# Attention of both query tiles as one pipeline of eight head pairs, its combination in two parts and the compressed rows through a ScalarE bank

## The chip, the core and the metric

The kernel runs on one core of a Trainium2 chip. The metric is the device time of one execution in microseconds; of a profile, the span from the first to the last instruction is given beside it. The core has TensorE (PE in the profile; PEld is its weight load), VectorE (DVE), ScalarE (ACT), GpSimd (POOL, idle here but for one instruction) and SyncE (SP), which issues nearly all DMAs.

## What is computed

Two layers over 256 tokens of width 1024, batch 1, all float32. Cut to what matters here:

```python
for l in range(2):
    mod = silu(c) @ ada_w[l] + ada_b[l]              # 6 modulation vectors
    sh1, sc1, g1, sh2, sc2, g2 = split(mod, 6)
    h = rmsnorm(x, norm1_g[l]) * (1 + sc1) + sh1
    p = h @ w_in[l]
    y_lru, y_cnv = rglru(p), conformer_conv(p)       # two short branches
    # attention: 8 heads of 64, 2 key/value groups, blocks of 128 queries
    pc = softmax(q @ kcmp.T)                         # over 15 compressed blocks
    o = gate0 * (pc @ vcmp) \
      + gate1 * (softmax(mask(q @ ks.T)) @ vs) \
      + gate2 * (softmax(mask(q @ kw.T)) @ vw)
    y = concat(rmsnorm(y_lru), rmsnorm(o), rmsnorm(y_cnv))
    x = x + g1 * (y @ w_out[l])
    x = x + g2 * hier_moe(rmsnorm(x) * (1 + sc2) + sh2)   # 16 experts, 2 per token
```

At 256 tokens every selected block and every window position is in reach, so both big branches are causal attention over 256 keys.

## The kernel before

Every engine has its instruction stream written out by hand, and semaphores join them. Results of TensorE go into eight PSUM banks. Banks 0 to 2 are handed round in turn to "ACT jobs" (drained by ScalarE), banks 3 to 5 to "DVE jobs" (drained by VectorE), and banks 6 and 7 (opsum) collect the products with the values. A job may be filled only when the job three before it in its own ring has been drained: act_job and dve_job wait for that count, act_free or dve_free, before the matmuls.

A layer goes: projections, conv and LRU branches, attention, output projection (L817), routing, eight expert pairs. Weights stream through a ring of six 2 MB slots in one fixed order; SyncE loads a slot when its last reader is done.

Attention works per tile t of 128 queries and per pair of heads. In the names of the trace, with the words used below:

- compressed scores: L495 on TensorE (hT<-bank L1260 on VectorE, the exponential L1102 on ScalarE), once a tile;
- scores of a pair: L509, against causal keys of both branches (128 columns a branch in tile 0, 256 in tile 1);
- maxima: VectorE adds the mask and takes row maxima of a pair, L1274 and L1187 (mx), and writes the scores to SBUF (xn);
- exponentials: ScalarE, L1110, four a pair; then the turned weights of the pair on TensorE, L524, copied to SBUF by ScalarE (even head, L915) and VectorE (odd head, L1292);
- values: L535, into opsum;
- compressed rows: L480, one matmul a tile, from the turned compressed weights (L516).

TensorE runs a tile as a pipeline of three stages: in step i scores of pair i, turned weights of pair i-1, values of pair i-2. With four pairs a tile this is six steps, and the next tile begins after the last.

Between them stand slices of modulation (L436, eight matmuls over one 2 MB slot): ada8 to ada11 in tile 0 of each layer, and in layer 0 also next0 to next3, the first two vectors of layer 1, in tile 1. mod_cols (L446, L1195, L1198) turns a modulation vector into columns.

VectorE combines the three branches: coefficients (L1233 to L1187, then L1237, which takes the compressed rows out of a DVE bank, weighted, to oatt), then combine (L1242, L1244 twice, and the sum of squares L1245). For tile 0 that falls in steps 0 and 1 of tile 1; for tile 1 after the last values. conv_rows (L1562, L1564) is unrelated work of the conv branch, placed in step 2 of tile 0.

After attention, out (L817) multiplies by w_out what is ready of both tiles. turn (L809) turns a tile's normalized attention rows when att_n says so.

## Time and profile before

| | us |
|---|---|
| median of 3 runs | 912.62 |
| lowest and highest | 909.53, 917.81 |
| profiled execution: device time | 909.78 |
| profiled execution: span | 908.0 |
| PE busy (MATMUL) in the span | 820.3 (90%) |
| DVE busy | 392.0 (43%) |
| ACT busy | 232.6 (26%) |

The profiled execution's own time is 1.8 us longer than its span and 2.8 us under the median. The attention of layer 0 lies from about 136.5 to 183.7 us of the span, that of layer 1 from 569.4 to 616.1. The first scores of a layer start the one, the first matmul of L817 ends it.

### The profile page before, as it was taken

The page shows a single profiled execution, that of the slowest core. Times are in us where ns is not written, and L with a number is a line of the kernel's source. Part 1 is how long each engine was busy: PE and PEld are TensorE (multiplying, and loading weights), DVE is VectorE, ACT ScalarE, POOL GpSimd, SP SyncE. Part 2 cuts the span into 40 slices and gives each one's busy share as a digit, 9 for nine tenths or more (in the row PEclk, how much of TensorE's full clock was granted, in tenths as well). Part 3 has the DMA queues.
Part 4 walks back from the last instruction along what each step waited for, and adds up shares of the span by engine and source line. Part 5 has one row for each costly group of instructions (what it writes and reads, how often), then busy time and mean ns, then how long its engine had stood idle before and what let it go on. Part 6 is the DMA issues. An engine that isn't in the chain of part 4 may idle for free.

```text
span 908.0 us, 14043 instructions
## 1 busy us (share of the span) xinstructions
PE 820.3 (90%) x5680; PEld 431.6 (48%) x5680; DVE 392.0 (43%) x1005; ACT 232.6 (26%) x521; POOL 0.5 (0%) x5
## 2 busy tenths in 40 slices
PE   3699989997999999998879999989799999999975
PEld 0387855544443444343348786554434344334331
DVE  0478455636532323332135845663553233333123
ACT  1421184604121111112031118550412111011103
POOL 0000000000000000000000000000000000000000
PEclk9899999998899999999989999989989999999998
DMA  9999579934499999999996557940449999999991
GB/s 332 387 384 303 186 275 388 407 136 186 177 422 420 421 420 420 421 420 421 411 387 237 202 186 244 405 186 1 185 157 420 422 420 422 420 420 420 419 373 70
DMA packets 77215, 293.54 MB, mean 323 GB/s; under 512 B 4308, under 2 KB 14676, under 8 KB 52568
## 3 DMA queue, kind: packets, MB, share of 16 engines
q1 hardware_dynamic: 76992, 292.01, 81.4%
q8 instruction: 49, 0.80, 0.4%
q10 hardware_dynamic: 152, 0.54, 0.2%
q14 instruction: 22, 0.18, 0.1%
HBM read 291.49 MB, written 1.05 MB: 322 GB/s over the span
## 4 chain that ended last, share of the span: by engine, by line
PE 80%; DVE 8%; ACT 6%; SPq 3%; issue 2%; DMA 2%; DVEq 0%; ACTq 0%
PE bank L595 25%; PE bank L619 13%; PE bank L390 12%; PE bank L817 6%; PE bank L548 4%; PE bank L636 4%; PE bank L436 3%; PE bank L559 2%; PE bank L400 2%; DMA ring<-w_in_in 2%; PE bank L535 2%; PE bank L509 1%; SPq L1738 1%; DVE xn L1274 1%; PE bank L607 1%
## 5 line engine op out<-in xcount | busy, mean ns | idle before, releaser
L595 PE MATMUL bank<-ring,arena 128*32 128x512 f32 x2048 | 226.6, 597 | 2.3 <-DVE arena L1187 2.3
L595 PEld LDWEIGHTS bank<-ring,arena 128*32 128x32 f32 x2048 | 65.8, 110 | 145.9 <-issue 145.6
L619 PE MATMUL bank<-ring,hidT 128*32 128x512 f32 x1024 | 114.9, 601 | 1.4 <-ACT hidT L994 1.4
L390 PE MATMUL bank<-hT,ring 128*128 128x256 f32 x512 | 114.3, 383 | 1.6 <-DMA ring<-w_in_in 1.6
L390 PEld LDWEIGHTS bank<-hT,ring 128*128 128x128 f32 x512 | 97.7, 192 | 20.5 <-issue 5.6
L436 PE MATMUL bank<-ring,scz 128*32 128x512 f32 x384 | 53.8, 684 | 20.1 <-DMA ring<-ada_w_in 20.1
L1335 DVE TENSOR_TENSOR arena<-bank,arena 128x512 f32<-128x512 f32 x16 | 11.1, 692 | 135.2 <-issue 85.8
L619 PEld LDWEIGHTS bank<-ring,hidT 128*32 128x32 f32 x1024 | 32.0, 111 | 71.8 <-issue 68.4
L1341 DVE SCALAR_TENSOR_TENSOR raw<-bank,wslot,grow 128x512 f32<-128x512 f32 x32 | 24.0, 751 | 92.6 <-PE bank L619 92.6
L1357 DVE TENSOR_TENSOR x<-bank,x 128x512 f32<-128x512 f32 x64 | 40.3, 685 | 49.7 <-PE bank L636 49.5
L817 PE MATMUL bank<-ring,yT 128*128 128x512 f32 x128 | 56.1, 593 | 2.0 <-DVE hT L1237 2.0
L636 PE MATMUL bank<-ysp,selT 128*128 128x512 f32 x128 | 38.5, 445 | 17.3 <-DVE ysp L1348 8.8
L1468 DVE SCALAR_TENSOR_TENSOR cacc<-vp,param,cacc 128x256 f32<-128x256 f32 x120 | 47.9, 480 | 0.1
L980 ACT ACTIVATE ysp<-raw 128x512 fp32r<-128x512 f32 x32 | 20.2, 630 | 95.9 <-DVE raw L1341 95.9
L966 ACT ACTIVATE xn<-bank 128x512 f32<-128x512 f32 x16 | 9.6, 598 | 136.3 <-PE bank L548 136.3
L636 PEld LDWEIGHTS bank<-ysp,selT 128*128 128x128 f32 x128 | 23.5, 202 | 38.8 <-issue 16.9
L988 ACT ACTIVATE arena<-bank 128x512 f32<-128x512 f32 x16 | 9.6, 598 | 123.9 <-PE bank L595 123.9
L817 PEld LDWEIGHTS bank<-ring,yT 128*128 128x128 f32 x128 | 23.8, 190 | 31.4 <-issue 27.7
L1110 ACT ACTIVATE xn<-xn,mx 128x128 f32<-128x128 f32 (+1 forms) x64 | 28.4, 445 | 25.2 <-DVE mx L1187 25.2
L436 PEld LDWEIGHTS bank<-ring,scz 128*32 128x32 f32 x384 | 11.6, 119 | 46.2 <-issue 33.3
L972 ACT ACTIVATE arena<-bank,cols,amul 128x128 f32<-128x128 f32 x64 | 24.1, 457 | 19.4 <-PE bank L559 19.4
L1187 DVE TENSOR_SCALAR arena<-bank,amul,cols 128x128 f32<-128x128 f32 x64 | 21.9, 405 | 12.6 <-PE bank L559 12.6
(247 smaller groups left out, 863.2 us busy)
## 6 DMA issues: line engine op xcount, KB each, us to landing
ring<-moe_w_gate_in SPq DMA_DIRECT2D x64, 1024.0 KB, 15.5
ring<-moe_w_up_in SPq DMA_DIRECT2D x64, 1024.0 KB, 16.8
ring<-moe_w_down_in SPq DMA_DIRECT2D x64, 1024.0 KB, 15.1
ring<-ada_w_in SPq DMA_DIRECT2D x24, 2048.0 KB, 15.2
ring<-w_in_in SPq DMA_DIRECT2D x8, 2048.0 KB, 19.0
ring<-w_out_in SPq DMA_DIRECT2D x4, 2048.0 KB, 20.1
ring<-cmp_k_w_in SPq DMA_DIRECT2D x2, 2048.0 KB, 16.1
ring<-cmp_v_w_in SPq DMA_DIRECT2D x2, 2048.0 KB, 11.6
```

What stands on the lines that cost most here:

```text
L390: last = mm(b[:, at + i * S:at + (i + 1) * S], w[:, k, c0 + i * P:c0 + (i + 1) * P], hT[:, k, :], start=(k == 0), stop=(k == KD - 1))
L436: last = mm(b[o:o + 32, :], scz[:, k, :], w[:, k, :], start=(k < 4), stop=(k >= 4))
L548: last = mm(b[:, :], sel[:, t, :], part[:, t, h * CH:(h + 1) * CH], start=(part is xnh and t == 0), stop=(part is xnl and t == TT - 1))
L595: last = mm(b[o:o + QUAD, :], xg[:, k, o:o + QUAD], w[j][:, (k % 4) * CH:(k % 4 + 1) * CH], start=(k == 0), stop=(k == KD - 1))
L619: last = mm(opsum[h][o:o + QUAD, :], hidT[i % 2][:, at:at + QUAD], w[c][:, j * D + h * CH:j * D + (h + 1) * CH], start=(m == 0 and j == 0) ...
L636: last = mm(b[:, :], selT[i % 2][:, t, :], ysp[:, part, h * CH:(h + 1) * CH], start=(part == 0), stop=(part == 1))
L817: last = mm(out[h, t][:, :], yT[:, k, t * P:(t + 1) * P], w[:, k, :], start=(k == 0), stop=(k == 5))
L972: last = A(xg[:, k, :], b[:, (k - 4) * P:(k - 3) * P], ACT.Identity, bias=cols[:, 2, k:k + 1], scale=amul[:, 1, k:k + 1])
L1110: last = A(seg, seg, ACT.Exp, bias=mx[:, h, 2 + ty:3 + ty], accum_out=sums[:, t, 1 + ty, h:h + 1])
L1341: step(V.scalar_tensor_tensor(ys[:, h * CH:(h + 1) * CH], opsum[h][:, :], wslot[:, 2:3], grow[:, h * CH:(h + 1) * CH], ALU.mult, ALU.mult) ...
L1357: step(V.tensor_tensor(dst, b[:, :], dst, ALU.add), "dve_free")
L1468: step(V.scalar_tensor_tensor(cacc[:, ct, :], vp[:, ct, j:j + S], cw[:, ct, j:j + 1], cacc[:, ct, :], ALU.mult, ALU.add), "conv_sum" if j ...
```

## The change

All pairs of a layer form one pipeline on TensorE, VectorE and ScalarE: ten steps i = 0 to 9, pair j of tile t at i = 4t + j. In a step the scores now stand ahead of the modulation slice. The compressed rows are a matmul of step 3 of the own tile and go to an ACT bank; ScalarE copies them unweighted to oatt. VectorE's combination is in two parts: weighted, two products out of opsum (otmp, and the new osum), in step 6 ahead of that step's maxima; and combine, which weights the compressed rows in SBUF and adds up, in step 7. The slice ada11 of layer 1 moves from tile 0 to pair 2 of tile 1.

```diff
         oatt = [hT[:, 2 * t:2 * t + 2, :].rearrange("p a b -> p (a b)") for t in range(TT)]
         otmp = hT[:, 6:8, :].rearrange("p a b -> p (a b)")
+        osum = arena[:, 2048:2560]
         scmp = hT[:, 4, 0:NH * NCMP]
...
         for l in range(L):
             for i in range(4):
-                SLICES[l, 0, 1 + i] = (l, 4 + i // 2, i % 2, l, "ada" + str(8 + i))
+                SLICES[(l, 0, 1 + i) if l < L - 1 or i < 3 else (l, 1, 3)] = (l, 4 + i // 2, i % 2, l, "ada" + str(8 + i))
                 if l < L - 1:
                     SLICES[l, 1, 1 + i] = (l + 1, i // 2, i % 2, l, "next" + str(i))
 
+        ORDER = {(l, t, i): SLICES[l, t, i + 1] for l in range(L) for t in range(TT) for i in range(4)
+                 if (l, t, i + 1) in SLICES}
...
             def compressed(l, t):
 
-                b = dve_job("ocmp", l, t)
+                b = act_job("ocmp", l, t)
                 wait_drained("pcT", l, t)
                 mm(b[:, :], pcT[0:NH * NCMP, :], vblk[:, :, :].rearrange("p a b -> p (a b)"),
-                   start=True, stop=True).then_inc(q["dve_full"], 1)
-
-            def attention(l, t):
+                   start=True, stop=True).then_inc(q["act_full"], 1)
...
+                for i in range(TT * NP + 2):
+                    t, j = divmod(i, NP)
+                    if i < TT * NP:
+                        if j == 0:
+                            compressed_scores(t)
+                        scores(t, j)
+                    if (l, t, j) in ORDER:
+                        modulation(*ORDER[l, t, j])
+                    if t == TT - 1 and j == 0:
                         mod_cols(l, 4)
-                    if 1 <= i <= NH // 2 and (l, t, i) in SLICES:
-                        modulation(*SLICES[l, t, i])
-                    if i < NH // 2:
...
-                    if i == 0 and t:
-                        compressed(l, t - 1)
-                    if i == 1:
+                    if j == 1 and t < TT:
                         b = act_job("pcT", l, t)
                         pe.wait_ge(q["cmp_p"], n("cmp_p"))
                         nc.tensor.transpose(b[0:NH * NCMP, 0:P], scmp, ident).then_inc(q["act_full"], 1)
-                    if 1 <= i <= NH // 2:
...
+                    if 1 <= i <= TT * NP:
+                        turned_weights(*divmod(i - 1, NP))
+                    if j == 3:
+                        compressed(l, t)
                     if i >= 2:
-                        for h in (2 * i - 4, 2 * i - 3):
...
-                            last.then_inc(q["pT_read"], 1)
+                        values(*divmod(i - 2, NP))
...
-                for t in range(TT):
-                    attention(l, t)
-                compressed(l, TT - 1)
+                attention(l)
...
-                for t in range(TT):
-                    w = (t + 1) * P
-                    act.wait_ge(q["cmp_s"], n("cmp_s"))
-                    A(scmp, scmp, ACT.Exp, scale=HD ** -0.5).then_inc(q["cmp_p"], 1)
-                    for i in range(NH // 2 + 1):
-                        if (l, t, i) in SLICES:
-                            modulation(*SLICES[l, t, i])
-                        for h in (2 * i, 2 * i + 1) if i < NH // 2 else ():
...
-                        if i == 1:
-                            evac(pcT[0:NH * NCMP, :], P, NH * NCMP)
-                        if i >= 1:
...
+                for i in range(TT * NH // 2 + 1):
+                    t, j = divmod(i, NH // 2)
+                    if j == 0 and t < TT:
+                        act.wait_ge(q["cmp_s"], n("cmp_s"))
+                        A(scmp, scmp, ACT.Exp, scale=HD ** -0.5).then_inc(q["cmp_p"], 1)
+                    for h in (2 * j, 2 * j + 1) if t < TT else ():
+                        act.wait_ge(q["s_ready"], n("s_ready"))
...
+                    if (l, t, j) in ORDER:
+                        modulation(*ORDER[l, t, j])
+                    if j == 1 and t < TT:
+                        evac(pcT[0:NH * NCMP, :], P, NH * NCMP)
+                    if i >= 1:
+                        t, j = divmod(i - 1, NH // 2)
+                        h = (l * TT + t) * NH + 2 * j
+                        if h >= 4:
+                            act.wait_ge(q["pT_read"], h - 3)
+                        evac(pT[h % 4][:, 0:2 * (t + 1) * P], 2 * (t + 1) * P)
+                    if i % (NH // 2) == 3:
+                        evac(oatt[i // (NH // 2)])
...
-                b = full()
-                do(V.tensor_tensor(heads(oatt[t]), heads(b[:, :]), weight(t, 0), ALU.mult), "dve_free")
-
-            def combine(t):
-
-                for j in range(2):
-                    do(V.tensor_tensor(heads(otmp), heads(opsum[j][:, :]), weight(t, 1 + j), ALU.mult),
-                       "o_free" if j else "dve_steps")
-                    do(V.tensor_tensor(oatt[t], oatt[t], otmp, ALU.add))
+
+            def weighted(t):
+
+                do(V.tensor_tensor(heads(otmp), heads(opsum[0][:, :]), weight(t, 1), ALU.mult))
+                do(V.tensor_tensor(heads(osum), heads(opsum[1][:, :]), weight(t, 2), ALU.mult), "o_free")
+
+            def combine(l, t):
+
+                wait_drained("ocmp", l, t)
+                do(V.tensor_tensor(heads(oatt[t]), heads(oatt[t]), weight(t, 0), ALU.mult))
+                do(V.tensor_tensor(oatt[t], oatt[t], otmp, ALU.add))
+                do(V.tensor_tensor(oatt[t], oatt[t], osum, ALU.add))
...
+                for i in range(TT * NP + 1):
+                    t, j = divmod(i, NP)
+                    if i < TT * NP:
+                        if j == 0:
+                            compressed_scores(t)
+                        if t and j == 2:
+                            coefficients(l, t - 1)
+                            weighted(t - 1)
+                        maxima(t, j)
+                    if t == TT - 1 and j == 0:
+                        mod_cols(l, 3)
+                    if j == 1 and t < TT:
                         vec.wait_ge(q["cmp_p"], l * TT + t + 1)
                         do(V.tensor_reduce(sums[:, t, 0, :], sc3, X, ALU.add))
                     if i >= 1:
-                        h = (l * TT + t) * NH + 2 * i - 1
+                        u, k = divmod(i - 1, NP)
+                        h = (l * TT + u) * NH + 2 * k + 1
                         b = full()
                         if h >= 4:
                             vec.wait_ge(q["pT_read"], h - 3)
-                        do(V.tensor_copy(pT[h % 4][:, 0:2 * w], b[:, 0:2 * w]), "dve_free")
+                        do(V.tensor_copy(pT[h % 4][:, 0:2 * (u + 1) * P], b[:, 0:2 * (u + 1) * P]), "dve_free")
                     if i == 2:
                         between()
-                    if i == 1 and t:
-                        combine(t - 1)
+                    if t and j == 3:
+                        combine(l, t - 1)
+
...
-                combine(TT - 1)
+                weighted(TT - 1)
+                combine(l, TT - 1)
```

The three order listings below are of layer 1. First TensorE (L495 and L500 compressed scores, L446 columns of a modulation vector, L509 scores, L480 and L483 compressed rows, L524 and L521 turned weights, L535 and L534 values), where tile 1 begins. Before:

```order
L535 MATMUL bank<-vwin,arena 128x64
L495 MATMUL bank<-kcmp,raw 128x15 [waits dve_free]
L495 MATMUL bank<-kcmp,raw 128x15 x3
L495 MATMUL bank<-kcmp,raw 128x15 [waits dve_free]
L495 MATMUL bank<-kcmp,raw 128x15 x3
L446 MATMUL bank<-const,acc 128x128 [waits dve_free,act_free]
L446 MATMUL bank<-const,acc 128x128 x3
L446 MATMUL bank<-const,acc 128x128 [waits dve_free]
L446 MATMUL bank<-const,acc 128x128 x3
L509 MATMUL bank<-kcat,raw 128x512 [waits dve_free]
L509 MATMUL bank<-kcat,raw 128x512
L480 MATMUL bank<-vp,hT 128x512 [waits act_free,dve_free]
```

The same place now:

```order
L521 MATMUL bank<-const,xn 128x128
L483 MATMUL bank<-vp,hT 128x512 [waits act_free]
L534 MATMUL bank<-vslc,arena 128x64 [waits act_free]
L534 MATMUL bank<-vwin,arena 128x64
L534 MATMUL bank<-vslc,arena 128x64 [waits dve_free]
L534 MATMUL bank<-vwin,arena 128x64
L500 MATMUL bank<-kcmp,raw 128x15 [waits dve_free]
L500 MATMUL bank<-kcmp,raw 128x15 x3
L500 MATMUL bank<-kcmp,raw 128x15 [waits dve_free]
L500 MATMUL bank<-kcmp,raw 128x15 x3
L509 MATMUL bank<-kcat,raw 128x512 [waits dve_free]
L509 MATMUL bank<-kcat,raw 128x512
```

The compressed scores of tile 1 used to stand behind the last values of tile 0, with the columns between them and the first scores. Now two steps of tile 0 are still to come behind them.

TensorE at the end of attention, before:

```order
L535 MATMUL bank<-vslc,arena 128x64 [waits act_free]
L535 MATMUL bank<-vslc,arena 128x64
L535 MATMUL bank<-vwin,arena 128x64 x2
L535 MATMUL bank<-vslc,arena 128x64 [waits dve_free]
L535 MATMUL bank<-vslc,arena 128x64
L535 MATMUL bank<-vwin,arena 128x64 x2
L480 MATMUL bank<-vp,hT 128x512 [waits act_free,dve_free]
L817 MATMUL bank<-ring,yT 128x512 [waits act_free,y_ready,dve_free,loaded4]
```

and now:

```order
L534 MATMUL bank<-vslc,arena 128x64 [waits act_free]
L534 MATMUL bank<-vslc,arena 128x64
L534 MATMUL bank<-vwin,arena 128x64 x2
L534 MATMUL bank<-vslc,arena 128x64 [waits dve_free]
L534 MATMUL bank<-vslc,arena 128x64
L534 MATMUL bank<-vwin,arena 128x64 x2
L835 MATMUL bank<-ring,yT 128x512 [waits act_free,y_ready,dve_free,loaded4]
```

The compressed rows, a DVE bank's matmul, stood between the last values and the output projection; they have left this place.

VectorE in tile 1 (L1274 and L1303 with ISA are the maxima, L1292 and L1332 the copy of turned weights). Before, steps 1 and 2:

```order
L1286 TENSOR_REDUCE sums<-hT 128x8 [waits cmp_p,s_ready]
L1292 COPY arena<-bank 128x512 [waits pT_read,dve_full,dve_steps]
L1242 TENSOR_TENSOR hT<-bank,coef 128x512 [waits dve_free]
L1244 TENSOR_TENSOR hT<-hT 128x512 [waits dve_steps]
L1242 TENSOR_TENSOR hT<-bank,coef 128x512 [waits dve_steps]
L1244 TENSOR_TENSOR hT<-hT 128x512 [waits o_free]
L1245 ISA hT,astat<-hT 128x512 [waits dve_steps]
L1245 ISA astat 128x1
L1274 ISA xn,mx<-bank,const 128x256 [waits act_full,dve_full,att_ss]
```

and now, the end of step 5 and the first of step 6:

```order
L1332 COPY arena<-bank 128x512 [waits pT_read,dve_full,dve_steps]
L1254 RECIPROCAL coef<-sums 128x24 [waits pT_read,dve_free]
L1255 TENSOR_TENSOR coef<-coef,gates 128x24 [waits dve_steps]
L1208 TENSOR_SCALAR coef<-coef,const 128x8 [waits dve_steps]
L1260 TENSOR_TENSOR hT<-bank,coef 128x512 [waits dve_steps]
L1261 TENSOR_TENSOR arena<-bank,coef 128x512 [waits dve_steps]
L1303 ISA xn,mx<-bank,const 128x256 [waits act_full,dve_full,o_free]
```

The full combination stood between the maxima of pair 1 and those of pair 2. Now coefficients and the two products out of opsum stand there, and the rest stands behind the copy of step 7.

## Rows read from the trace of the kernel before

**Rows 1.** Busy time by stretch: us, each engine's busy us, PEclk (TensorE's granted clock), DMA share, GB/s

```profile
590.00:593.40 3.40, 3.21 (x6) 0.83 (x6) 1.61 (x9) 0.45 (x2) 0.00 (x0) 0.57 1.01 422
603.60:607.00 3.40, 2.66 (x7) 1.19 (x8) 1.94 (x9) 2.40 (x9) 0.00 (x0) 0.58 0.00 0
155.00:183.70 28.70, 27.17 (x202) 16.08 (x202) 18.60 (x67) 14.57 (x44) 0.00 (x0) 1.00 1.04 405
588.00:616.00 28.00, 22.98 (x137) 15.29 (x135) 18.57 (x67) 12.52 (x40) 0.00 (x0) 0.88 0.44 183
```

**Rows 2.** TensorE's timeline, layer 1, tile 1: start, us, line, operands; brackets: idle before, releaser

```profile
590.19 1.85 PE L509 MATMUL bank<-kcat,raw 64*128 64x512 f32 x4 [0.22 <-DVE cols L1195]
591.97 2.06 PE L480 MATMUL bank<-vp,hT 120*128 120x512 f32 x2
...
597.63 1.13 PE L509 MATMUL bank<-kcat,raw 64*128 64x512 f32 x4 [1.26 <-DVE mx L1274]
...
600.96 0.66 PE L535 MATMUL bank<-vslc,arena 128*128 128x64 f32 x4 [1.18 <-DVE hT L1242]
...
604.34 2.08 PE L509 MATMUL bank<-kcat,raw 64*128 64x512 f32 x4 [1.38 <-DVE mx L1274]
606.35 1.65 PE L524 MATMUL bank<-const,xn 128*128 128x128 f32 x8
...
616.05 7.11 PE L817 MATMUL bank<-ring,yT 128*128 128x512 f32 x16 [1.00 <-DVE hT L1237]
...
630.29 0.60 PE L809 MATMUL bank<-const,hT 128*128 128x128 f32 x4
```

**Rows 3.** TensorE's timeline, layer 0, tile 1

```profile
157.24 1.13 PE L509 MATMUL bank<-kcat,raw 64*128 64x512 f32 x4 [0.22 <-DVE cols L1195]
158.30 1.12 PE L480 MATMUL bank<-vp,hT 120*128 120x512 f32 x2
...
167.73 0.66 PE L535 MATMUL bank<-vslc,arena 128*128 128x64 f32 x4 [0.33 <-DVE hT L1242]
...
171.51 1.13 PE L509 MATMUL bank<-kcat,raw 64*128 64x512 f32 x4
172.57 1.09 PE L524 MATMUL bank<-const,xn 128*128 128x128 f32 x8
173.50 0.56 PE L535 MATMUL bank<-vslc,arena 128*128 128x64 f32 x4
...
175.33 1.92 PE L436 MATMUL bank<-ring,scz 128*32 128x512 f32 x16
...
183.72 6.68 PE L817 MATMUL bank<-ring,yT 128*128 128x512 f32 x15 [1.01 <-DVE hT L1237]
```

**Rows 4.** VectorE's timeline, layer 1, same columns

```profile
579.53 1.75 DVE L1562 RECIPROCAL yT<-yT 128x256 f32<-128x256 f32 x1
...
592.10 0.43 DVE L1274 CUSTOM_DVE_ANT_0 xn<-bank,const 128x256 f32<-128x256 f32 x1 [1.65 <-PE bank L509]
...
594.13 0.30 DVE L1233 RECIPROCAL coef<-sums 128x24 f32<-128x24 f32 x1
...
594.96 0.69 DVE L1237 TENSOR_TENSOR hT<-bank,coef 128x512 f32<-128x512 f32 x1
...
598.76 0.69 DVE L1242 TENSOR_TENSOR hT<-bank,coef 128x512 f32<-128x512 f32 x1
...
602.40 0.42 DVE L1274 CUSTOM_DVE_ANT_0 xn<-bank,const 128x256 f32<-128x256 f32 x1
...
628.53 0.48 DVE L1187 TENSOR_SCALAR hT<-hT,astat 128x512 f32<-128x512 f32 x1
```

**Rows 5.** Groups on ScalarE, attention of layer 1: count, busy us, mean ns, idle before

```profile
L1110 ACT ACTIVATE xn<-xn,mx 128x256 f32<-128x256 f32 x16 | 8.0, 500 | 9.9 <-DVE mx L1187 9.9
```

**Rows 6.** DMA issues of one ring slot each at 143.9 and 151.8: us to landing

```profile
ring<-ada_w_in SPq DMA_DIRECT2D x1, 2048.0 KB, 16.7
...
ring<-w_out_in SPq DMA_DIRECT2D x1, 2048.0 KB, 19.6
```

More of the change, by code:

```diff
@@ L500, in attention, with compressed_scores @@
[L500 to L513 removed]
+                def compressed_scores(t):
+                    for par in range(2):
+                        b = dve_job("scmp", l, t, par)
+                        for h in range(par, NH, 2):
+                            qh, o, g = query(t, h)
+                            last = mm(b[:, h * 16:h * 16 + NCMP], qh, kcmp[o:o + HD, g * NCMP:(g + 1) * NCMP],
+                                      start=True, stop=True)
+                        last.then_inc(q["dve_full"], 1)
@@ new lines, in values @@
+                def values(t, i):
+                    nb = t + 1
+                    for h in (2 * i, 2 * i + 1):
+                        if h == 0 and (l or t):
+                            pe.wait_ge(q["o_free"], n("o_free"))
+                        wait_drained("pT", (l * TT + t) * NH + h)
+                        for ty in range(2):
+                            for kb in range(nb):
+                                last = mm(opsum[ty][:, h * HD:(h + 1) * HD],
+                                          pT[h % 4][:, (ty * nb + kb) * P:(ty * nb + kb + 1) * P],
+                                          V[ty][:, kb, (h // GQA) * HD:(h // GQA + 1) * HD],
+                                          start=(kb == 0), stop=(kb == nb - 1))
+                        last.then_inc(q["pT_read"], 1)
@@ L1565, in conv_rows @@
                                                   ALU.mult, ALU.mult), "y_ready" if ct else "dve_steps")
-                for t in range(TT):
-                    attention(l, t, between=conv_rows if t == 0 else lambda: None)
+                attention(l, between=conv_rows)
                 def attention_columns(t):
```

103 lines of the change are left out of this document (40 added, 63 removed).

## The prediction

> **What bounds the kernel now.** I read the cores' view first, then the chain of work that ended last, then TensorE's timeline through both attentions, and last the waits of VectorE and ScalarE there. The chain lies on TensorE for most of the span, so a microsecond is worth something only where TensorE sits idle or runs slowly. The stretches of the second tiles show where that is [rows 1]. In layer 0 TensorE is busy 27.17 of 28.70 us at full clock: its four modulation slices fill what the attention leaves open. In layer 1 nothing fills it: 22.98 of 28.00 us busy, mean clock 0.88, and two stretches of 3.4 us at about 0.57, that is mostly at the lower of the two levels, 1.2 GHz instead of 2.4.
>
> The timeline of layer 1 names the waits [rows 2]: 0.22 us before the scores of pair 0, 1.26 before those of pair 2 and 1.38 before those of pair 3 (a VectorE bank not yet drained by the maxima), 1.18 before the first values (the combination of tile 0 still reads opsum), and 1.00 before the output projection (the compressed rows not yet taken out of their DVE bank). Together 5.04 us. The same places in layer 0 show 0.22, 0.33 and 1.01, together 1.56 us [rows 3].
>
> The lower clock shows in four groups of layer 1, against the same group at full clock in layer 0 [rows 2, 3]: scores 1.85 against 1.13, compressed rows 2.06 against 1.12, scores 2.08 against 1.13, turned weights 1.65 against 1.09. The excess is 0.72 + 0.94 + 0.95 + 0.56 = 3.17 us; the first of the two stretches is 1.66 of it, the second 1.51.
>
> **The change, part by part.** TensorE's work is not changed by one instruction in count; all that can be gained is the 5.04 + 1.56 us of waits and the 3.17 us of low clock, together 9.77 us.
>
> The pipeline over the tile boundary. Price of a step of tile 1 on TensorE at full clock, from starts in [rows 3]: scores 172.57 - 171.51 = 1.06, turned weights 173.50 - 172.57 = 0.93, values 175.33 - 173.50 = 1.83, together 3.82 us; a modulation slice 1.92. VectorE needs for a pair the maxima, 594.13 - 592.10 = 2.03 [rows 4], and one copy of 0.69 like its other passes of 512 columns, 2.7 us. ScalarE needs four exponentials of 0.50 [rows 5] and a copy of like size, under 3 us. So in steady steps of tile 1 TensorE is the slowest of the three even without a slice, and its waits in layer 1 come from where the pipeline is emptied and from what VectorE is given between maxima. Before, that was coefficients and L1237 between pairs 0 and 1 (594.96 - 594.13 = 0.83, and 0.72) and the whole combination between pairs 1 and 2 (602.40 - 598.76 = 3.64 us) [rows 4].
>
> I walked layer 1 step by step with these durations, each instruction starting at the latest of its engine, its operands and its bank, and set the start equal to that of before. The places that matter:
> - Step 3, the first without a slice now. conv_rows has just held VectorE (1.75 us for its reciprocal alone [rows 4]), so the maxima of pair 3 are late. TensorE has the turned weights of pair 2, the compressed rows and the values of pair 1 in front of the compressed scores of tile 1, some 2.5 us, and comes out even.
> - Step 4. Compressed scores, scores, then the columns of vector 4 and the turned weights of pair 3, each in a DVE bank drained by the maxima of pair 4, which only just began. I find two waits, 0.4 and 0.2 us; rounded down to 0.5 us for both, as each ends with a bank that the maxima free in steps of about 0.4 us (first row of 592.10 [rows 4]).
> - Step 6. Coefficients and weighted, 0.83 + 2 x 0.72 = 2.3 us, hold the maxima of pair 6. TensorE has in that time the moved slice of 1.92 us, turned weights of pair 5 and values of pair 4. The opsum it needs for these values is free 1 us or so earlier than it arrives. The turned weights of pair 6 in step 7 then wait for nothing, by a margin of 0.2 us.
> - Steps 7 and 8. combine is four passes of 0.72, 2.9 us, and the copy of the last turned weights stands behind it. The last values arrive within 0.1 us of that copy's end.
>
> So of 5.04 + 3.17 = 8.21 us in layer 1 some 0.5 comes back: gain 7.7. The slice itself costs its 1.92 us in either place. Its slot is read about 11 us later, so the second half of the first pair's w_up is loaded later, but the DMA share there is 0.02 to 0.00 after 602 us in the windows, as in the second of [rows 1]: the queue has nothing else to do until the output projection ends.
>
> Layer 0: all three waits stand at places that are dissolved, and TensorE has 1.92 us more in every step to cover VectorE. Gain 1.56. Slices are read up to 3.7 us earlier, so their landings have to be looked at: the slot issued at 143.9 lands 16.7 us later, at 160.6, and out1, issued at 151.8, 19.6 later, at 171.4 [rows 6]. The one is read at 175.3 before [rows 3] and would be at 171.8; out1 is read in the second half of the first group of L817, some 3.5 us behind its start at 183.7 [rows 3], and would be 1.6 us earlier. Hidden, by over 11 us.
>
> The compressed rows through ScalarE. VectorE makes as many passes for a tile as before, six. ScalarE gets one copy of 512 columns a tile; it has 9.9 us of waits for the maxima alone in tile 1 [rows 5], so that is covered. What decides is that the output projection's third DVE bank no longer waits for L1237: the 1.00 and 1.01 us counted above. The price is in tile 1's combination behind attention: weighting the compressed rows now comes after the turn of tile 0, 0.72 us later. The normalization of tile 1 started at 628.53 and lasted 0.48, the turn began at 630.29 [rows 2, 4]: 1.28 us of slack, 0.56 left. Hidden.
>
> Sum: 7.7 + 1.56 = 9.3 us (9.26). From the profiled execution's 909.78 that makes 900.5; it lay 2.84 us under the median, so the median goes from 912.62 to **903.3 us**. That is 1.02% faster; 1%, 9.1 us, is about what a measurement of this kernel can tell from no change, and I am right at it.
>
> The clock is the weak term. The first scores of pair 0 in layer 1 fell into the low stretch after a wait of only 0.22 us, and in layer 0 the same instructions with the same 0.22 us stayed at full clock [rows 1 to 3]. So filling the gaps makes the low stretches rarer, and no row says that they vanish.
>
> The Trainium skill (TensorE: Matmul & The Clock Gate, section "HAM oscillation — how this bites in real kernels") asks for a TensorE that is kept from idling so that its clock stays up. By that rule both low stretches of layer 1 go, as in the sum. The two 0.22 us waits above, with different clocks behind them, agree with it only in part; the other reading is the first rival.
>
> **The rivals.**
> - The clock drops again. The steps 3 to 5 of layer 1 have no slice any more and two small waits, and its density is no higher than that ahead of the drop at 590. One stretch costs 1.66 us by the first of the two above: 905.0; two, 906.6. For it: the drop after 0.22 us. Against: all of layer 0's second tile at 1.00.
> - VectorE becomes the late one. The margins of 0.2 us in step 7 and 0.1 in step 8 are thinner than my walk is exact. If coefficients and weighted fall on the path of pair 6 with their full 2.3 us, as the old combination did on pair 2, the result is 905.6. For it: the old waits all had VectorE as releaser. Against: TensorE has 1.9 us of slice just there in layer 1 and in every step in layer 0.
> - The end stays. If something else is late at the output projection (a copy by ScalarE, y_ready), 1.0 us a layer comes back: 905.3. Also the case of a change that does less than it says.
> - Slower: the low clock is held through the attention of layer 1. A stretch of 3.4 us costs 1.66, so the gain of 9.3 is used up after 5.6 of them, 19 us at 1.2 GHz. If it held from the first scores to the output projection, 38 us or 11 stretches, the cost is 18 us: 921. For it: nothing but the two short drops. Against: in no part of either attention does a drop outlast one stretch.
>
> **How the numbers follow.** Forecast 0.48; clock drops once or twice more 0.25; VectorE late 0.15; the end stays 0.05; slower 0.03; 0.04 for what I do not see, either way. The three middle cases give 905 to 907, and with two of them at once 909. On the other side the low stretch at the very start of each attention could shift by luck: a step like it costs 1.5 to 1.7 us in each layer, 900.0 at best, and the median of three runs is itself loose by some us (909.53 to 917.81). Range 897.5 to 910.0. Faster by over 1%: the forecast itself stands 0.2 us beyond the bound, but a median that a high third run had not pulled up makes the measured gain no smaller, so nearly all of the forecast's half and a little of the rest, 0.5. Within 1%: 0.46. Slower by over 1%: 0.04.
>
> **What would show it.** In the trace after: between the last values and the output projection no wait (before 1.0 us in both layers). The attention of layer 1 takes 38.9 us instead of 46.6, that of layer 0 45.6 instead of 47.2. In layer 1, granted clock 1.00 from step 1 on; the wait before the first values of tile 1 gone; two short waits for DVE banks in step 4. The prediction is wrong if a wait for the maxima of pair 6 or for the copy of step 8 of over 0.5 us shows, if low stretches stand in the attention of layer 1 behind its first 4 us, or if the gain of attention is given back in routing or in the expert pairs, whose length I took as unchanged.

## Result and the profile after

The changed kernel takes 899.06 us (median of 4 runs, 895.90 to 902.23), the kernel before in the same session 911.92 (4 runs, 909.53 to 917.81). The ratio is 0.9839, 95% interval 0.9800 to 0.9877: faster by 1.6%, some 14.7 us, where I had forecast 9.3 us and 903.3. (The ratio isn't the quotient of the two medians, which is 0.9859 or 12.9 us; with four runs a side that lies within the interval.) The time lies inside the range, but the gain is clearly over the 1% at which I had put it. The span of the profiled execution is 894.1 us against 908.0.

To see where the 13.9 us of the two spans lie I cut each at four events: the first scores of either layer and the first output-projection matmul of either layer.

| us | before | after | gain | forecast |
|---|---|---|---|---|
| start to scores of layer 0 | 136.54 | 137.22 | -0.68 | 0 |
| attention of layer 0 | 47.18 | 44.25 | 2.93 | 1.56 |
| from there to scores of layer 1 | 385.72 | 384.10 | 1.62 | 0 |
| attention of layer 1 | 46.61 | 39.21 | 7.40 | 7.7 |
| from there to the end | 291.91 | 289.33 | 2.58 | 0 |

TensorE's timeline after, layer 1, the lines that answer to [rows 2]: L500 are the compressed scores of tile 1, L449 the columns, L521 turned weights, L483 compressed rows, L534 values, L835 the output projection.

```profile
565.57 1.22 PE L509 MATMUL bank<-kcat,raw 64*128 64x256 f32 x4 [1.58 <-DVE hT L1287]
566.73 3.64 PE L439 MATMUL bank<-ring,scz 128*32 128x512 f32 x16
...
580.89 1.81 PE L500 MATMUL bank<-kcmp,raw 64*128 64x15 f32 x16 [0.19 <-DVE mx L1303]
582.65 1.13 PE L509 MATMUL bank<-kcat,raw 64*128 64x512 f32 x4
583.71 0.71 PE L449 MATMUL bank<-const,acc 128*128 128x128 f32 x4
584.71 0.71 PE L449 MATMUL bank<-const,acc 128*128 128x128 f32 x4 [0.29 <-DVE mx L1303]
...
590.13 1.13 PE L509 MATMUL bank<-kcat,raw 64*128 64x512 f32 x4
591.19 1.92 PE L439 MATMUL bank<-ring,scz 128*32 128x512 f32 x16
...
595.80 1.13 PE L509 MATMUL bank<-kcat,raw 64*128 64x512 f32 x4
...
604.34 0.61 PE L534 MATMUL bank<-vwin,arena 128*128 128x64 f32 x4
604.78 1.51 PE L835 MATMUL bank<-ring,yT 128*128 128x512 f32 x3
```

All four scores of tile 1 take 1.13 us, the five waits of [rows 2] are gone, and two short ones have come in step 4, 0.19 + 0.29 = 0.48 us. Between the last values and the output projection nothing is left. The same by stretches, in the columns of [rows 1]: the start of layer 1's attention, the rest of it, and the second part of layer 0's.

```profile
565.60:570.10 4.50, 4.50 (x20) 1.07 (x20) 2.00 (x13) 1.95 (x9) 0.00 (x0) 0.50 1.05 387
576.00:604.80 28.80, 28.14 (x210) 21.20 (x206) 22.44 (x79) 17.90 (x61) 0.00 (x0) 1.00 0.74 296
152.00:181.50 29.50, 29.50 (x234) 19.66 (x232) 18.43 (x69) 18.07 (x57) 0.00 (x0) 1.00 1.04 401
```

In layer 1 TensorE is busy 28.14 of 28.80 us at full clock, where it was 22.98 of 28.00 at 0.88 [rows 1]; in layer 0 it has no idle time. In layer 1 only the very start of attention is at the lower clock (0.50); layer 0 has such a start too, in both kernels. VectorE at the place of the split combination, columns as in [rows 4]:

```profile
592.09 0.69 DVE L1260 TENSOR_TENSOR hT<-bank,coef 128x512 f32<-128x512 f32 x1
592.82 0.69 DVE L1261 TENSOR_TENSOR arena<-bank,coef 128x512 f32<-128x512 f32 x1
593.54 0.42 DVE L1303 CUSTOM_DVE_ANT_0 xn<-bank,const 128x256 f32<-128x256 f32 x1
...
599.81 0.69 DVE L1266 TENSOR_TENSOR hT<-hT,coef 128x512 f32<-128x512 f32 x1
...
602.73 0.69 DVE L1332 COPY arena<-bank 128x512 f32<-128x512 f32 x1
...
617.96 0.49 DVE L1208 TENSOR_SCALAR hT<-hT,astat 128x512 f32<-128x512 f32 x1
```

weighted ends at 593.51, the first values of tile 1 start at 593.97: the wait of 1.18 us there is now a slack of 0.46. The last copy of turned weights ends at 603.42, the values that read it start at 603.00 with the even head and at 603.89 with the odd one. The normalization ends at 618.45 and the turn starts at 619.01: 0.56 us of slack, as forecast.

### The profile page after: what moved, and what is told of

It reads as the page before. It is cut to its first block, busy times and chain, and to the rows that moved or that the text cites. A ratio compares the mean times of both kernels' runs of the same rounds, so it can differ in the third digit from the quotient of the medians.

```text
span 894.1 us, 14047 instructions
## 1 busy us (share of the span) xinstructions
PE 811.3 (91%) x5680; PEld 428.6 (48%) x5680; DVE 391.7 (44%) x1005; ACT 233.9 (26%) x525; POOL 0.5 (0%) x5
## 3 DMA queue, kind: packets, MB, share of 16 engines
q1 hardware_dynamic: 76992, 292.01, 82.9%
HBM read 291.49 MB, written 1.05 MB: 327 GB/s over the span
## 4 chain that ended last, share of the span: by engine, by line
PE 82%; ACT 6%; DVE 5%; SPq 3%; issue 2%; DMA 2%; DVEq 0%; ACTq 0%
PE bank L615 25%; PE bank L639 13%; PE bank L393 13%; PE bank L835 6%; PE bank L568 4%; PE bank L656 4%; PE bank L439 3%; PE bank L534 2%; PE bank L579 2%; PE bank L403 2%; DMA ring<-w_in_in 2%; PE bank L509 2%; SPq L1779 1%; PE bank L521 1%; PE bank L627 1%
## 5 line engine op out<-in xcount | busy, mean ns | idle before, releaser
L835 PE MATMUL bank<-ring,yT 128*128 128x512 f32 x128 | 56.0, 593 | 0.0
L835 PEld LDWEIGHTS bank<-ring,yT 128*128 128x128 f32 x128 | 23.9, 190 | 27.7 <-issue 27.7
```

The lines of the kernel that those rows point to most:

```text
L835: last = mm(out[h, t][:, :], yT[:, k, t * P:(t + 1) * P], w[:, k, :], start=(k == 0), stop=(k == 5))
```

## The experiments

**Is the gain real, and how far does one profile speak for a kernel?** The same two files again, five rounds and three.

> The changed kernel unchanged, for a second profile and more runs. Of the 13.9 us by which the span fell, 10.3 lie in the two attentions (2.9 and 7.4) and 3.5 outside them. Theory A: those 3.5 are chance, since they stand where TensorE's low-clock stretches fell differently in the two profiled executions. Then this profile shows the two attentions at 44.2 and 39.2 us again (within 0.5 us), while the parts between and behind them move by 1 to 4 us, and the ratio over five rounds lies nearer to a gain of 11 us (0.988) than to 14.7. Rival B: the change itself shortens what lies outside (the order in which the engines enter the later stages). Then the outside parts repeat within 0.3 us and the ratio stays at 0.984.

> The kernel before, unchanged, for a second profile. Theory A: attention again 47.2 us in layer 0 and 46 to 47.5 in layer 1, the parts outside differ from the first profile by 1 to 4 us with the places of the low-clock stretches. Rival B: all parts repeat within 0.3 us. Ratio 1.00 within 0.004 by both.

Measured: the changed kernel 898.06 us (6 runs, 894.94 to 901.79), ratio 0.9833 (0.9792 to 0.9873); the kernel before against itself 912.39 us, ratio 1.0000 (0.9967 to 1.0032). So the gain stands, and it stays at the 0.984 of rival B, while the profile moves outside attention as theory A said (293.47 us behind it instead of 289.33). But the second profile of before differs from the first in one place of attention, the scores of pair 0 in tile 1 of layer 0:

```profile
159.65 1.77 PE L509 MATMUL bank<-kcat,raw 64*128 64x512 f32 x4 [0.22 <-DVE cols L1195]
161.35 2.07 PE L480 MATMUL bank<-vp,hT 120*128 120x512 f32 x2
```

They took 1.13 and 1.12 us in the profile that I had [rows 3]. Its window 159 to 163 us has a granted clock of 0.63, and attention lasts 49.37 us instead of 47.18. Was that the exception or the rule? Four more profiles:

> A third profile of the kernel before. Open: layer 0's attention was 47.18 us in the first profile of before and 49.37 in the second, where a low-clock stretch stood at the start of tile 1 (the scores at 1.77, the compressed rows at 2.07). Theory D: the emptied boundary between the tiles brings such a stretch in some executions, so this profile shows 47.2 or 49.4 and nothing between; rival: the second profile was an exception.

> A fourth profile of the kernel before, for the same count: layer 0's attention 47.2 or 49.4 us.

> A fifth profile of the kernel before. Runs of it lie near 910 to 912 and near 915 to 918. Theory: the upper group has one to three more low-clock stretches in the attentions and around them; if this execution is of that group, its attentions together are over 97 us (so far 93.8, 96.0, 95.4, 96.0).

> A third profile of the changed kernel. Theory D: with no emptied boundary, no low-clock stretch stands in layer 0's attention behind its first 5 us, and the attentions take 44.2 and 39.2 us a third time. Rival: the low stretches are as likely in the changed kernel, and one shows in one of three profiles.

All profiles of the two kernels by the same cuts:

| us | attention 0 | between | attention 1 | rest | span |
|---|---|---|---|---|---|
| before, first | 47.18 | 385.72 | 46.61 | 291.91 | 908.0 |
| before, again | 49.37 | 384.83 | 46.59 | 292.01 | 911.1 |
| before, third | 49.46 | 385.12 | 45.97 | 291.96 | 909.3 |
| before, fourth | 49.39 | 384.74 | 46.60 | 291.97 | 909.7 |
| before, fifth | 47.22 | 384.56 | 46.83 | 292.78 | 907.5 |
| after, first | 44.25 | 384.10 | 39.21 | 289.33 | 894.1 |
| after, again | 44.28 | 384.77 | 39.14 | 293.47 | 897.9 |
| after, third | 44.85 | 385.94 | 39.29 | 289.81 | 896.5 |
| after, fourth | 44.99 | 384.88 | 39.18 | 293.51 | 899.8 |

Three of five profiles of before have the low stretch in layer 0. In layer 1 of before the one at the scores of pair 0 stands in three of five as well, not all the same ones, and the one at the scores of pair 3 in all five. Of the four profiles of after none has a low stretch in layer 0 behind its first 6 us, but the third has one in layer 1, where the short waits of step 4 are:

```profile
581.88 1.81 PE L500 MATMUL bank<-kcmp,raw 64*128 64x15 f32 x16 [0.19 <-DVE mx L1303]
583.64 1.13 PE L509 MATMUL bank<-kcat,raw 64*128 64x512 f32 x4
584.70 2.12 PE L449 MATMUL bank<-const,acc 128*128 128x128 f32 x8
```

```profile
585.00:588.70 3.70, 3.62 (x20) 3.22 (x18) 2.70 (x14) 2.38 (x9) 0.00 (x0) 0.54 1.02 425
```

From the columns to the scores of pair 5 it took 588.88 - 584.70 = 4.18 us there and 586.93 - 583.71 = 3.22 in the first profile of after, 0.96 more. That the attention of 39.29 us doesn't show it is luck: its start was 0.6 us shorter. The low stretch at the start of an attention comes in two sizes, 4.1 or 4.7 us from the first scores to the second, in both kernels and both layers.

The means are 48.52 and 44.59, 46.52 and 39.21: attention gives 3.9 + 7.3 = 11.2 us. The parts outside differ by 0.1 and 0.6 us in the mean, so I put the 1.62 and 2.58 us of the first pair down to chance: the instructions there are the same, and the rest of after alone ranges over 4.2 us.

**What is each part of the change worth?** First the pipeline emptied between the tiles again, in all three engines, with the split combination, the ScalarE bank and the moved slice kept (coefficients and weighted one pair earlier):

```diff
-                for i in range(TT * NP + 2):
-                    t, j = divmod(i, NP)
+                for t in range(TT):
+                    for j in range(NP + 2):
...
-                        if t and j == 2:
+                        if t and j == 1:
                             coefficients(l, t - 1)
                             weighted(t - 1)
```

> The changed kernel with the pipeline emptied between the tiles on all three engines, as it was; compressed rows through ScalarE, split combination (its first part ahead of the maxima of pair 1 of tile 1, its second behind the copy of step 3) and the moved slice stay. Theory (the waits at the boundary are the gain): layer 1's attention takes 3 to 4 us more than the changed kernel's 39.2, layer 0's 0.5 to 1 us more than 44.2, together 4 us, ratio to before 0.990. Rival (the split of the combination and the bank at the end are the gain, the boundary is hidden): under 1 us more in both layers together, ratio 0.984 to 0.986.

Measured: 910.08 us, ratio 0.9951 (0.9925 to 0.9977); attention 48.74 and 45.42 us. Against the changed kernel's first profile 4.5 and 6.2 us come back, more than the 0.5 to 1 and 3 to 4 expected. In layer 1:

```profile
585.89 0.41 PE L521 MATMUL bank<-const,xn 128*128 128x128 f32 x2 [1.40 <-ACT xn L1126]
586.66 0.41 PE L521 MATMUL bank<-const,xn 128*128 128x128 f32 x2 [0.36 <-ACT xn L1126]
...
596.49 1.86 PE L509 MATMUL bank<-kcat,raw 64*128 64x512 f32 x4 [0.33 <-DVE cols L1216]
601.00 1.13 PE L509 MATMUL bank<-kcat,raw 64*128 64x512 f32 x4 [1.52 <-DVE mx L1303]
```

```profile
587.80:598.00 10.20, 9.88 (x42) 6.82 (x40) 4.52 (x21) 2.41 (x9) 0.00 (x0) 0.50 0.82 340
```

The waits at the boundary are back, the one of the maxima too, and behind the first two TensorE runs at the lower clock without a break for 10.2 us, the longest low stretch in any attention here; layer 0 has one of 3.9 us. By the starts of its groups against those of the changed kernel the long one is worth an estimated 4.6 us of the 6.2. It isn't before's boundary to the letter: in layer 0 waits for a copy of ScalarE (0.71, 0.68 us) stand where before had none. Without the joined pipeline most of the gain is lost, by the clock as much as by the waits. It isn't enough alone:

```diff
                             weighted(t - 1)
+                            combine(l, t - 1)
...
-                    if t and j == 3:
-                        combine(l, t - 1)
```

> The changed kernel with the whole combination ahead of the maxima of pair 6: the second part, four passes of 0.72 us, moves from behind the copy of step 7 to where coefficients and the first part stand. Theory: 2.3 + 2.9 = 5.2 us of VectorE in one place are more than TensorE has in hand with one slice (1.92 us), so in layer 1 the scores of pair 7 and the turned weights of pair 6 wait 2 to 3 us: layer 1's attention 41.2 to 42.2 us instead of 39.2, layer 0's within 1 us of 44.2, ratio 0.987. Rival: the split is worth nothing, as VectorE catches up by the end of the pipeline: both layers within 0.3 us.

Measured: 907.76 us, ratio 0.9942 (0.9916 to 0.9969); attention 48.36 and 43.30 us, 4.1 more in each layer. One row per layer tells why:

```profile
603.25 2.08 PE L509 MATMUL bank<-kcat,raw 64*128 64x512 f32 x4 [2.52 <-DVE mx L1303]
```

The scores of pair 7 wait for maxima that stand behind the whole combination, and then run at the lower clock (layer 0: 1.57 us of wait, scores 2.04, though I had expected its slices to hide the combination; 0.6 us of its 4.1 is a longer low start). So the parts don't add up: without the split 8.2 us of attention come back, without the joining 10.7, and all of them together had gained 10.3 in the first pair. The slice in its old place, `SLICES[l, 0, 1 + i]` for all:

> The changed kernel with slice ada11 of layer 1 back in step 3 of tile 0. Theory from the prediction: VectorE's three long pieces in step 6 (coefficients and the two products out of opsum, 2.3 us) need the slice as cover there; without it the turned weights of pairs 6 and 7 wait 1 to 1.5 us, and the two waits of step 4 (0.19 and 0.29 in the trace) vanish, so layer 1's attention takes 39.7 to 40.5 us instead of 39.2. Rival: TensorE has enough in hand without it, layer 1 within 0.3 us of 39.2 or lower.

Measured: 898.25 us, ratio 0.9846 (0.9797 to 0.9896). Attention of layer 1 40.23 us, 1.0 more, from one wait:

```profile
595.50 0.66 PE L534 MATMUL bank<-vslc,arena 128*128 128x64 f32 x4 [1.28 <-DVE arena L1261]
```

That is the cover for coefficients and weighted which I had given the moved slice, though I had expected the waits at the turned weights and found this one at the first values, for opsum. In the timed runs this 1.0 us can't be told from nothing (0.9846 against 0.9833). Of the two waits of step 4 the one of 0.19 us went and the one of 0.29 stood as before, so a slice in step 3 hides only the first. Last the end alone, on the kernel before: compressed rows in a matmul of their own tile's step 3, an ACT bank, the copy by ScalarE, and the product in SBUF:

```diff
-                b = dve_job("ocmp", l, t)
+                b = act_job("ocmp", l, t)
...
+                    if i == 3:
+                        compressed(l, t)
...
+                        if i == 3:
+                            evac(oatt[t])
```

> The kernel before with one part of the change: the compressed rows are a matmul of step 3 of the own tile into an ACT bank, ScalarE copies them, VectorE weights them in SBUF. The wait ahead of the output projection (row: 1.01 us) goes. Theory C: a wait costs more than its idle row, because the matmuls beside it no longer run into each other: from the start of the last compressed-rows matmul to the output projection it was 2.08 us, and the same matmul inside the row of others takes 0.86, so 1.22 a layer. Then layer 0's attention takes 47.18 - 1.2 = 46.0 us. Rival: the idle row is the whole cost, 46.2. The two differ by little here; what tells them apart is the sum over all places of layer 0 in the changed kernel, where rows give 1.56 and the attention got 2.93 shorter. Time by both: 2 to 3 us under before, ratio 0.997 to 0.998. Low stretches in both attentions as before (theory D: they come from the emptied boundary, which stays).

Measured: 911.21 us, ratio 0.9974 (0.9949 to 0.9999). The wait at the end is gone in both layers, but attention of layer 0 takes 46.25 us, only 0.93 less, and layer 1 46.65, nothing less:

```profile
168.82 0.66 PE L535 MATMUL bank<-vslc,arena 128*128 128x64 f32 x4 [0.83 <-DVE hT L1243]
```

This row is of layer 0. With the compressed rows' own weighting still in front of the combination, and TensorE earlier by the matmul that left, the wait for opsum grew from 0.33 to 0.83 us. In layer 1 the waits for VectorE and ScalarE in tile 1 grew instead: 1.05 us at the scores of pair 1, where the first profile had none, 0.39 at the turned weights of pair 1, and 1.63 instead of 1.26 at the scores of pair 2. So this run doesn't tell 46.0 from 46.2, the two prices of the end.

**What does a wait cost beside its row?** The reverse: the changed kernel with only the end of tile 1 as before.

```diff
-                b = act_job("ocmp", l, t)
+                b = (dve_job if t else act_job)("ocmp", l, t)
...
                 attention(l)
+                compressed(l, TT - 1)
...
+                if t:
+                    b = full()
+                    do(V.tensor_tensor(heads(oatt[t]), heads(b[:, :]), weight(t, 0), ALU.mult), "dve_free")
```

> The changed kernel with the compressed rows of tile 1 back behind the last values, in a DVE bank that VectorE empties with the weighted product: the old wait ahead of the output projection comes back. Theory C (a wait costs more than its row): the wait's row shows 1.0 us, and layer 0's attention is 1.2 us or more longer than the changed kernel's 44.25 to 44.85, layer 1's likewise than 39.1 to 39.3, 2.4 us and more together. Rival: 1.0 us each.

Measured: 903.20 us in its one run. The rows say 1.00 us in layer 0 and 1.01 in layer 1:

```profile
182.23 3.24 PE L836 MATMUL bank<-ring,yT 128*128 128x512 f32 x7 [1.00 <-DVE hT L1260]
...
606.00 1.08 PE L483 MATMUL bank<-vp,hT 120*128 120x512 f32 x2
608.08 2.38 PE L836 MATMUL bank<-ring,yT 128*128 128x512 f32 x5 [1.01 <-DVE hT L1260]
```

Attention became 45.49 and 40.70 us. In layer 0 the changed kernel's first profile, whose low start is of the same size, has 44.25: 1.24 us more. In layer 1 the 1.5 us more are no measure, since other things changed as well: a shorter low start, a low stretch at 584.7 to 587.6 in step 4, and a new wait of 0.20 us at the values of pair 5. The start of the output projection stands 2.08 us behind that of the compressed rows, where the values followed 0.86 us behind them in the changed kernel (174.48 to 175.34 us): the wait costs 1.22 us there, not 1.0. The rows of the compressed rows show why: 1.02 us long there, of which 0.16 overlap the next row, and 1.08 long here, with no overlap.

**Can the low clock at the start be filled too?** Both kernels have 1.0 to 1.6 us of idle time before the first scores of a layer and a low stretch around them, in both layers. The first slice was put into that place, between the compressed scores and the first scores (on ScalarE behind the exponential of scmp):

```diff
                         if j == 0:
                             compressed_scores(t)
+                        if i == 0:
+                            modulation(*ORDER[l, t, j])
                         scores(t, j)
-                    if (l, t, j) in ORDER:
+                    if i and (l, t, j) in ORDER:
```

> The changed kernel with modulation slice 0 between the compressed scores and the first scores of a layer, where TensorE waits 1.58 us for VectorE and where a low-clock stretch stands in every profile so far. Theory: the slice fills the wait, 1.58 us and some refill in each layer, and the low stretch at the start of attention (excess about 1.3 in the slice, 0.3 in scores) goes with it: attention from the compressed scores on 3.2 us shorter in each layer, 891 to 893 us. Rival: VectorE's chain (compressed scores, maxima) is what ends last in the first steps, and the wait moves behind the slice, to the turned weights of pair 0: gain under 1 us a layer; or the low stretch comes anyway, then 1.6 us a layer.

> The kernel with slice 0 ahead of the first scores, again, beside the changed kernel on the same chip. Theory: 1.6 us of wait less 0.8 that came back in step 1, in both layers, and the low stretch of layer 1's start gone (about 2 us): 3 to 4 us under the changed kernel, 894 to 895. Rival: the first comparison (0.9808 against 0.9833, intervals of 0.004) was noise, within 1 us of it.

> The changed kernel beside it: 898 us, ratio to before 0.983 to 0.985.

Measured: 894.84 us, ratio 0.9808 (0.9767 to 0.9850); then, over five rounds and in one session with the changed kernel, 894.91 (893.48 to 896.03), ratio 0.9776 (0.9760 to 0.9792), against the changed kernel's 900.98 (896.09 to 901.94), ratio 0.9825 (0.9800 to 0.9850). By the ratios of the last session it is 0.5%, some 4.5 us, faster than the changed kernel, and the intervals just part (0.9792, 0.9800); the first comparison, across two sessions, gave half of that with overlapping intervals. Its rows at the start of layer 1's attention:

```profile
564.42 1.92 PE L439 MATMUL bank<-ring,scz 128*32 128x512 f32 x16
566.27 0.70 PE L509 MATMUL bank<-kcat,raw 64*128 64x256 f32 x4
567.76 0.70 PE L509 MATMUL bank<-kcat,raw 64*128 64x256 f32 x4 [0.79 <-DVE mx L1307]
568.39 1.92 PE L439 MATMUL bank<-ring,scz 128*32 128x512 f32 x16
```

The slice takes 1.92 us instead of 3.64 and covers the 1.58. A wait of 0.79 us for the maxima of pair 0 is new. From the compressed scores to the output projection layer 1 takes 39.06 us instead of 42.32. In layer 0 the low stretch merely moved onto the slice (3.60 us) in this profile, and 47.36 became 46.68. In the later profile it was the other way about: no low stretch in layer 0, 45.00 us, and one in step 4 of layer 1 (577.7 to 580.6), 40.01 us. Two further attempts: against the 0.19 and 0.29 us, layer 1's third slice sent to pair 0 of tile 1 (`(l, 1, 2 * i - 3)`), and against the new wait, the second slice into step 0 behind the scores (`FIRST[l]` before the first scores, `ORDER[l, 0, 0] = ORDER.pop((l, 0, 1))`).

> As the kernel with slice 0 ahead of the first scores, and slice ada10 of layer 1 also moved, to pair 1 - 1 = 0 of tile 1 ahead of the columns, where two waits of 0.19 and 0.29 us stand. Theory: the waits of step 4 go, 0.5 us and refill, 0.7 us in layer 1; tile 0 keeps two slices in layer 1 and has now steps 2 and 3 bare, where conv_rows holds VectorE 2.8 us: a wait of 0.5 to 1.5 us appears at the compressed scores of tile 1, so in all between 0.5 us better and 1 us worse than the kernel without this move. Rival: no wait in steps 2 and 3, 0.7 better.

> As the kernel with slice 0 ahead of the first scores, and slice 1 between the scores of pairs 0 and 1, where TensorE then waited 0.80 us in both layers for a bank that the maxima of pair 0 drain; step 1 has no slice any more. Theory: the 0.80 goes, and the turned weights of pair 0 wait about 0.3 us instead (the pair's maxima and exponentials take 3.1 us from its scores, against 2.7 us of slice, scores and the turned compressed weights): 0.5 us less a layer, 894 us. Rival: VectorE and ScalarE set the pace through the first steps, no gain.

Measured: 897.92 us, ratio 0.9841 (0.9794 to 0.9887), and 895.63, ratio 0.9824 (0.9784 to 0.9864). Neither is better than one slice first. In the one the slice that left tile 0 lets the maxima fall behind, in the other the wait moves a pair on, and both profiles have a low stretch in step 4 of layer 1:

```profile
576.69 1.81 PE L500 MATMUL bank<-kcmp,raw 64*128 64x15 f32 x16 [0.70 <-DVE mx L1307]
```

```profile
570.91 0.70 PE L512 MATMUL bank<-kcat,raw 64*128 64x256 f32 x4 [0.84 <-DVE mx L1310]
```

## Why the prediction came out short

**Layer 1: right in the waits and nearly in size.** "Gain 7.7" was 7.4 in the first pair and 7.3 in the means. The two waits of step 4, "rounded down to 0.5 us for both", measured 0.19 + 0.29. The steps on pair 6 held by 0.46 us where I had given the opsum 1 us, the copy of step 8 held by about 0.5 us where I had given 0.1, and the turn kept 0.56 us as worked out. The moved slice is the cover I took it for: without it 1.28 us of wait come at that place. The clock was less sure than this sum had it. "Low stretches ... behind its first 4 us" was a sign of being wrong, and it showed: the low start lasted to 5 us behind the first scores in the first profile, and one profile of four has a low stretch in step 4.

**The failed step: "Layer 0 ... Gain 1.56".** It measured 2.93 us in the first pair and 3.9 in the means, so of the 5.4 us by which the ratio's 14.7 us exceed the forecast it holds 1.4 to 2.4. Two errors are in it.
- It took three idle rows for the price of three waits. The distances between starts give more. End: 183.72 - 181.64 = 2.08 before, 0.86 for the same matmuls without a wait, 1.22 instead of 1.01. Columns of vector 4, behind which the scores of pair 0 waited: 157.24 - 155.86 = 1.38 against 0.99 after (158.71 - 157.72), 0.39 instead of 0.22. First values: 167.73 - 166.31 = 1.42 against 0.93, 0.49 instead of 0.33. Together 2.10 instead of 1.56. The other 0.8 us of 2.93 are spread over places with no idle row, such as 0.4 at the end of tile 0, where the pipeline ran empty, and 0.2 at tile 0's compressed rows.
- It took "all of layer 0's second tile at 1.00" for the kernel's behaviour. It was that one execution's: three of five profiles of before have a stretch at the lower clock there, and the way from the scores of pair 0 to those of pair 1 takes 5.56 to 5.61 us with it and 3.97 without: 1.6 us, 1.0 on average over the five. The changed kernel has none there, and that is the further 1.0 us. (The attentions with it are 2.2 us longer; the other 0.6 is their longer low start.)

In layer 1 the same kind of excess should be in it, but chance ran against it: from the first scores to the second it is 570.30 - 565.57 = 4.73 us in the first profile of after, before 573.57 - 569.44 = 4.13. Three of four profiles of after have the longer start there, one of five of before.

**The sum "together 9.77 us" of all that can be gained** was sound as a list of causes, but made from the rows of one profile, and so too small as a ceiling: the mean of attention gave 11.2. Some 0.8 us more lie outside attention, within chance. Together the profiles have 12.0 us between their mean spans, 909.1 and 897.1. The timed runs say 14.7 to 16.0 (1.61%, 1.67% and 1.75% of 912 to 915 us). The runs of before explain part of it: they cluster at 908 to 913 and at 914 to 918 us, with 15 of 23 in the upper group in the session of the first experiments and all 9 in that of the last. All five profiles of before are of the lower group (909.28 to 912.94 us). The mean granted clock of each run tells something of the upper group: in that first session its 15 runs have 0.950 to 0.963, on average 0.955, and the 8 of the lower group 0.962 to 0.968, on average 0.966. As an estimate, with only 0.5 and 1.0 as levels, that is 20 us more at the lower clock, enough for the 5.9 us between the groups by the 1.6 us that a stretch of some 3.5 us costs. In the last session before has 0.950 to 0.963 and the changed kernel 0.960 to 0.970. Where in the kernel these stretches stand no profile shows, so this part of the gain, 3 to 4 us beyond the profiles, stays open in its cause. The sessions also ran on different chips, so the share of the upper group may be a matter of the chip. I had treated the highest of my three runs, 917.81, as a stray.

**The rivals.** "The clock drops again" did occur where I had put it, in step 4 of layer 1, but in one of four profiles and for 0.96 us instead of 1.66. Four profiles of variants have it in step 4 as well (the old end, two with other slice positions, one of two with the slice first). "VectorE becomes the late one" is real once the split is undone (2.52 us) or the slice isn't moved (1.28), not in the kernel as it is. "The end stays" is refuted, and the end alone has shown itself nearly worthless (0.9974), because waits earlier in tile 1 grew in its place. Nothing was slower than before.

The Trainium skill (TensorE: Matmul & The Clock Gate, section "HAM oscillation — how this bites in real kernels") asks that TensorE be kept from idling for the sake of its clock, and I had set a rival of 0.25 against that outcome. The traces agree with the page in the main: with the gaps filled, both low stretches of layer 1's second tile went in three of four profiles, and with gaps put back (1.40 us in the emptied pipeline, 2.52 in the unsplit combination) low stretches followed. The fourth profile, which fell in step 4 behind a wait of only 0.19 us, bears out the other reading.

## What to carry to other kernels

An idle row is a lower bound: price a wait by the distance between the starts around it, against the same distance where nothing waits, and add the gaps that have no row. Whether a stretch falls to the lower clock varies between executions of one kernel, so a clock of 1.00 in one profile doesn't show that a place is safe; look at several profiles before a gain near 1% is put down to either side. A large pass that holds back a bank's reader is worth splitting at the point from which the others wait (here opsum), and the split and the joined pipeline pay in full only together: with either one missing 0.5 to 0.6% of the 1.6 to 1.8% were left.

## What was not expected of the hardware

- The clock fell behind a wait of only 0.22 us in three of five executions and stayed up in two, with the same instructions ahead, in layer 0 (scores 1.77 to 1.82 us against 1.13) and, in a different three of the five, in layer 1 (1.85 to 1.92).
- One kernel spreads over 4 to 9 us between executions in a session (907.98 to 918.14 over all), in two clusters, and the changed one over 7 (894.94 to 902.23); with the slice first the five runs of the last session lie within 2.6 us.
- An idle time of 1.01 us by its row cost 1.22 us on TensorE, one of 0.22 cost 0.39.
